# A hybrid decoder layer on one core: rounded three-part branch projections, 16-bit mask constants and a wider output product

**Profiler page.** The page is one execution under the profiler, slowest core; times in us unless marked ns, Lnnn a source line. Parts: engine busy times, 40 slices in busy tenths (PEclk is TensorE's granted clock), DMA queues, the critical chain, the costliest instruction groups (busy, mean ns, idle before and its releaser), DMA issues.

```text
span 1721.9 us, 44900 instructions
## 1 busy us (share of the span) xinstructions
PE 1650.2 (96%) x19072; PEld 905.3 (53%) x19072; DVE 560.3 (33%) x1351; ACT 420.2 (24%) x857; POOL 279.5 (16%) x353
## 2 busy tenths in 40 slices
PE   7999897799999989999999999999999999999996
PEld 5658896485588973343344344344334334434434
DVE  1448465651335553132132132122122213213212
ACT  3253333463123411121111111121111111111111
POOL 4000620100000020112212212121221221221211
PEclk9999999899999989999999999999999999999998
DMA  9850000301421289999999999999999999999983
GB/s 368 339 208 1 3 5 34 139 9 49 147 98 36 98 341 336 354 399 392 389 410 395 394 400 398 384 408 397 386 400 402 390 397 405 394 395 400 402 350 122
DMA packets 87472, 489.69 MB, mean 284 GB/s; under 512 B 15092, under 2 KB 17201, under 8 KB 34503
## 3 DMA queue, kind: packets, MB, share of 16 engines
q1 hardware_dynamic: 77260, 470.76, 68.7%
q0 software_dynamic: 7504, 16.80, 4.1%
q10 hardware_dynamic: 2636, 1.08, 0.3%
HBM read 478.61 MB, written 19.55 MB: 289 GB/s over the span
## 4 chain that ended last, share of the span: by engine, by line
PE 60%; issue 1%; DVE 1%; DMA 0%; ACT 0%; POOL 0%; POOLq 0%; DVEq 0%; ACTq 0%
PE bank L2151 37%; PE bank L2162 18%; PE bank L2142 1%; PE bank L2175 1%; PE bank L2163 1%; PE bank L2152 1%; DMA out_dram<-sb_x 0%; PE bank L2190 0%; PE bank L2185 0%; DVE sb_y L2373 0%; DVE sb_biased L2354 0%; POOL sb_bias L2309 0%; POOLq L2043 0%; ACT sb_bias L2253 0%; ACT sb_xT L2242 0%
## 5 line engine op out<-in xcount | busy, mean ns | idle before, releaser
L2151 PE MATMUL bank<-sb_w_raw,sb_xT 128*32 128x512 f32 x4608 | 668.1, 594 | 2.5 <-ACT sb_xT L2242 1.4
L2152 PE MATMUL bank<-sb_w_raw,sb_xT 128*32 128x512 f32 x1536 | 667.6, 594 | 0.0
L2151 PEld LDWEIGHTS bank<-sb_w_raw,sb_xT 128*32 128x32 f32 x4608 | 186.4, 110 | 449.7 <-issue 446.7
L2162 PE MATMUL bank<-sb_w_raw,sb_aT 128*32 128x256 f32 x4608 | 339.6, 381 | 2.1 <-DVE sb_aT L2351 2.1
L2163 PE MATMUL bank<-sb_w_raw,sb_aT 128*32 128x256 f32 x1536 | 339.2, 381 | 0.0
L2354 DVE TENSOR_TENSOR sb_biased<-bank,sb_bias 128x512 f32<-128x512 f32 x96 | 60.4, 685 | 610.2 <-PE bank L2152 537.2
L2162 PEld LDWEIGHTS bank<-sb_w_raw,sb_aT 128*32 128x32 f32 x4608 | 188.5, 110 | 131.6 <-DVE sb_y L2373 2.3
L2253 ACT COPY sb_bias<-sb_last_quarter 32x1536 f32<-32x1536 f32 x32 | 47.0, 1467 | 494.2 <-POOL sb_last_quarter L2310 494.1
L2163 PEld LDWEIGHTS bank<-sb_w_raw,sb_aT 128*32 128x32 f32 x1536 | 166.8, 110 | 0.0
L2152 PEld LDWEIGHTS bank<-sb_w_raw,sb_xT 128*32 128x32 f32 x1536 | 166.3, 110 | 0.0
L2305 POOL TENSOR_TENSOR sb_tick<-sb_ones 128x1 f32<-128x1 f32 x93 | 34.6, 372 | 573.1 <-DVE sb_y L2373 230.0
(11 more groups left out here) (477 smaller groups left out, 2169.5 us busy)
## 6 DMA issues: line engine op xcount, KB each, us to landing
sb_w_raw<-in_w_gate_up_dram SPq DMA_DIRECT2D x256, 1024.0 KB, 16.8
sb_w_raw<-in_w_down_dram SPq DMA_DIRECT2D x128, 1024.0 KB, 17.4
sb_ring<-in_w_in_dram SPq DMA_DIRECT2D x7, 2048.0 KB, 12.6
sb_x<-in_ada_w_dram SPq DMA_DIRECT2D x8, 1024.0 KB, 9.6
sb_mod<-in_ada_w_dram SPq DMA_DIRECT2D x8, 1024.0 KB, 8.2
sb_ring<-in_ada_w_dram SPq DMA_DIRECT2D x6, 1024.0 KB, 15.3
sb_x<-in_x_dram SPq DMA_DIRECT2D x2, 2048.0 KB, 9.7
sb_ring<-in_w_out_dram SPq DMA_DIRECT2D x2, 2048.0 KB, 7.9
```

The lines of the kernel that those rows point to most:

```text
L2151: te.matmul(up_bank[r][at, :], g.xT[:, k, at], g.w_raw[:, s, 512 * r:512 * r + 512], start=first, stop=last)
L2152: mm = te.matmul(up_bank[r][CAP:P, :], g.xT[:, k, STRIP * r:STRIP * r + STRIP], g.w_raw[:, s, 512 * G:2048], start=first, stop=last)
L2162: te.matmul(down_bank[j][at, 0:256], g.aT[:, k, at], g.w_raw[:, s, 1024 * r + 256 * j:1024 * r + 256 * j + 256], start=first, stop=last)
```

**Timings so far.**

| | us |
|---|---|
| median of 3 runs | 1727.34 (1726.8 to 1729.84) |
| the profiled execution | 1723.64 |
| its span in the trace | 1721.9 |
| attention units | 341.4 to 399 |
| branch products | 402.4 to 457.0 |
| gate products | 457.0 to 547.0 |
| output product, to the end of the block | 548.0 to 595.4 |
| routing, to the first expert product | 595.7 to 641.5 |
| experts, to the end | 641.5 to 1721.9 |

**Task.**

```
h      = adaLN1(RMSNorm(x), c)
o_a    = causal_attention(q, k, v) @ w_o_mla        # 512x512 @ 512x1024
o_b    = rwkv7(h) @ rwkv_w_o                        # 512x512 @ 512x1024
merged = sigmoid(h @ w_ga) * o_a + sigmoid(h @ w_gb) * o_b
x      = x + gate1(c) * (merged @ w_out)            # 512x1024 @ 1024x1024
x      = x + gate2(c) * MoE(adaLN2(RMSNorm(x), c))  # top 4 of 32 experts, f32 weights
```

**Patch.**

1. **Branch products.** `oT`, `yT` and the two weights are split into high and low parts, and each of the 16 tiles becomes 12 rounded products of 128 x 512 (8 with the high part of the activations, then 4 with the low part) in place of 4 f32 ones. ScalarE writes `oT` rounded at once, VectorE subtracts it from the banks that still hold it (`ol0` to `ol3`). ScalarE rounds `yT` (`yh`), VectorE subtracts (`yl`). The weight is split in 16 pieces of 128 columns, one for each tile: ScalarE `wh0` to `wh15`, into three buffers in turn, VectorE `wl0` to `wl15`, in place in the ring slot. The first three are split in the attention, behind units 25 to 27 of ScalarE and one unit later on VectorE. TensorE waits for `wl` j before tile j. The splits of p0 and p1 move among them.
2. **GpSimd** waits for tile `oa4` before it rounds the low part of h.
3. **Mask.** The identity and the mask are copied to bf16 by GpSimd among the constants at the kernel's start, and the mask product reads these.
4. **Output product.** 8 tiles of 128 x 512 in two column halves. The four last pieces are now four inner blocks by 512 columns: p8 and p9 for the first half, p10 and p11 for the second. The first half goes by inner blocks for all four tiles, the second does so for its first four inner blocks and then goes tile by tile. TensorE waits for all gate tiles to be read before it starts. VectorE's and ScalarE's splits of p9 stand between m3 and m4 and between s3 and s4. VectorE's steps are 512 wide, ScalarE's squares two of 256 for each tile.
5. The banks of the output stage's tiles start at bank 4 instead of 0.

```
+O_AHEAD = 3
+def branch_piece(g, j):
+    chunk, at = (OA, OB)[j // KD], slice(P * (j % KD), P * (j % KD) + P)
+    return slot(g, chunk)[:, :, at], g.o_hi[:, j % O_AHEAD, :, :], low_slot(g, chunk)[:, :, at]
+def branch_hi(g, sc, j):
+    raw, hi, _ = branch_piece(g, j)
+    return sc.copy(hi, raw)
+def branch_lo(g, ve, j):
+    raw, hi, lo = branch_piece(g, j)
+    return ve.tensor_tensor(lo, raw, hi.bitcast(F32), ALU.subtract)
...
+    step(pool.tensor_copy(g.causal_b[:, :], g.causal[:, :]))
+    step(pool.tensor_copy(g.ident_b[:, :], g.ident[:, :]))
...
-                te.matmul(bank[:, n - P:n], g.ident[:, :], g.causal[:, :], start=False, stop=True).then_inc(*pe(f"s{u}"))
+                te.matmul(bank[:, n - P:n], g.ident_b[:, :], g.causal_b[:, :], start=False, stop=True).then_inc(*pe(f"s{u}"))
...
+                if u in AHEAD_AT:
+                    sc.wait_ge(*chunk_loaded(g, OA))
+                    branch_hi(g, sc, AHEAD_AT.index(u)).then_inc(*act(f"wh{AHEAD_AT.index(u)}"))
...
-                    product(f"o{x}{i}", [(slot(g, o)[:, k, P * i:P * i + P], src[:, k, :]) for k in range(FT)])
+            for j in js:
...
+                if j >= O_AHEAD:
+                    te.wait_ge(*vec.at(f"wl{j}"))
...
+                for f in fs:
+                    te.matmul(bank[name][:, :], w_hi[:, f, :], hi[:, f, :], start=(f == 0), stop=False)
+                    te.matmul(bank[name][:, :], w_lo[:, f, :], hi[:, f, :], start=False, stop=False)
+                for f in fs:
+                    if j % KD == 0:
+                        te.wait_ge(*vec.at(f"ol{f}" if j == 0 else f"yl{f}"))
+                    mm = te.matmul(bank[name][:, :], w_hi[:, f, :], lo[:, f, :], start=False, stop=(f == FT - 1))
+                mm.then_inc(*pe(name))
...
+            po.wait_ge(*pe.at("oa4"))
...
+            for n in range(2):
                 for t in ts:
+                    freed(f"w{t}{n}")
+            te.wait_ge(*vec.at("p8"))
+            for k in ks:
+                if k == FT:
+                    te.wait_ge(*vec.at("p9"))
+                mm = rounded_sums(0, k, lambda: te.wait_ge(*act.at(f"m{k}")), lambda: te.wait_ge(*vec.at(f"s{k}")))
...
+            def weight_hi(j):
+                sc.wait_ge(*chunk_loaded(g, (OA, OB)[j // KD]))
+                sc.wait_ge(*pe.at(tiles[j - O_AHEAD]))
+                branch_hi(g, sc, j).then_inc(*act(f"wh{j}"))
+            for f in fs:
+                sc.copy(g.yT_hi[:, f, :], g.yT[:, f, :]).then_inc(*act(f"yh{f}"))
+            for i in ks:
                 branch(i)
+                weight_hi(i + O_AHEAD)
+                if i % 4 == 3:
+                    split_hi(i // 4)
+            for j in js[KD + O_AHEAD:]:
+                weight_hi(j)
...
+            for f in fs:
+                ve.tensor_tensor(g.oT_lo[:, f, :], g.ps[f][:, :], g.oT_hi[:, f, :].bitcast(F32), ALU.subtract).then_inc(*vec(f"ol{f}"))
+            weight_lo(O_AHEAD)
+            for f in fs:
+                ve.wait_ge(*act.at(f"yh{f}"))
+                ve.tensor_tensor(g.yT_lo[:, f, :], g.yT[:, f, :], g.yT_hi[:, f, :].bitcast(F32), ALU.subtract).then_inc(*vec(f"yl{f}"))
+            for j in js[O_AHEAD + 1:KD + O_AHEAD]:
+                weight_lo(j)
+                if j in (6, 10):
+                    split_lo(j // 4 - 1)
+            for i in ks:
                 branch(i)
+                if KD + O_AHEAD + i < len(js):
+                    weight_lo(KD + O_AHEAD + i)
...
-                    ve.tensor_tensor(g.gated[:, 0, 0:256], bank[name][:, 0:256], g.mod[:, 0, at], ALU.mult).then_inc(*vec(name))
+                    ve.tensor_tensor(g.gated[:, 0, :], bank[name][:, :], g.mod[:, 0, at], ALU.mult).then_inc(*vec(name))
```

More of the change, by code:

```diff
@@ L1206, in phase_mla @@
         SCALE = float(QK) ** -0.5
+        AHEAD_AT = [25 + i for i in range(O_AHEAD)]
         maxs, negs, sums = (g.stat[:, i, :] for i in range(3))
@@ L1478, in phase_output @@
-        pe = g.steps(ctx, "e_pe", tiles)
-        act = g.steps(ctx, "e_act", names("oa{}", 4) + ["p0"] + names("oa{}", 8)[4:] + ["p1"]
+        through = [f"g{x}{2 * i + 1}" for x in "ab" for i in range(4)] + ["w_k3", "w30"]
+        pe = g.steps(ctx, "e_pe", tiles[:-8] + ["w_k3"] + tiles[-8:])
+        js, fs = range(2 * KD), range(FT)
+        act = g.steps(ctx, "e_act", names("yh{}", FT) + [x for i in ks for x in [f"oa{i}", f"wh{i + O_AHEAD}"] + ([f"p{i // 4}"] if i % 4 == 3 else [])]
+                      + [f"wh{j}" for j in js[KD + O_AHEAD:]]
@@ L1483, in phase_output @@
         both = [x for i in ks[:-1] for x in ((f"gb{i}", f"m{i}") + ((f"p{6 + i // 2}",) if i % 2 else ()))] + ["s0", "gb7", "m7"]
[L1484 to L1486 removed]
+        evens = [x for n in range(2) for t in ts for x in ([f"w{t}{n}", f"x_w{t}{n}"] + (["p11"] if (t, n) == (3, 0) else []))]
@@ new lines, in phase_output @@
+        vec = g.steps(ctx, "e_vec", names("ol{}", FT) + [f"wl{O_AHEAD}"] + names("yl{}", FT) + [x for j in js[O_AHEAD + 1:KD + O_AHEAD] for x in [f"wl{j}"] + ([f"p{j // 4 - 1}"] if j in (6, 10) else [])]
+                      + [x for i in ks for x in [f"ob{i}"] + ([f"wl{KD + O_AHEAD + i}"] if O_AHEAD + i < KD else [])]
+                      + [x for i in range(4) for x in (f"ga{2 * i}", f"ga{2 * i + 1}", f"p{i + 2}")] + both + names("s{}", 8)[1:4] + ["p9"] + names("s{}", 8)[4:] + ["p10"] + evens)
@@ L1487, in phase_output, with wide @@
         block = ctx.enter_context(nc.Block())
-        bank = {n: g.ps[j % 8] for j, n in enumerate(tiles)}
+        bank = {n: g.ps[(j + 4) % 8] for j, n in enumerate(tiles)}
+        def wide(buf, b):
+            return buf[:, b, :, :].rearrange("p (k r) n -> p k (r n)", r=2)
         reader = {n: (act if n[0] == "g" or n[:2] == "oa" else vec) for n in tiles}
@@ L1547, in _ @@
+                lo_wait()
                 for t in ts:
                     at = slice(P * t, P * t + P)
-                    mm = te.matmul(bank[f"w{t}0"][:, 0:256], g.l_lo[:, k, at], w_hi, start=False, stop=(k == KD - 1))
-                    if k == KD - 1:
+                    mm = te.matmul(bank[f"w{t}{n}"][:, :], g.l_lo[:, k, at], w_hi, start=False, stop=(k == KD - 1))
+                    if n == 0 and k == KD - 1:
                         mm.then_inc(*pe(f"w{t}0"))
-            for n in range(1, 4):
-                te.wait_ge(*vec.at(f"p{8 + n}"))
-                w_hi, w_lo = g.g_hi[:, n % 2, :, :], g.g_lo[:, n % 2, :, :]
+                return mm
@@ new lines, in _ @@
+            te.wait_ge(*vec.at("p10"))
+            for k in range(FT):
+                rounded_sums(1, k, lambda: None, lambda: None)
+            te.wait_ge(*vec.at("p11"))
+            for t in ts:
+                at = slice(P * t, P * t + P)
+                for k in range(FT, KD):
+                    w_hi, w_lo = (wide(buf, 1)[:, k % FT, :] for buf in (g.g_hi, g.g_lo))
+                    te.matmul(bank[f"w{t}1"][:, :], g.l_hi[:, k, at], w_hi, start=False, stop=False)
+                    te.matmul(bank[f"w{t}1"][:, :], g.l_hi[:, k, at], w_lo, start=False, stop=False)
+                    mm = te.matmul(bank[f"w{t}1"][:, :], g.l_lo[:, k, at], w_hi, start=False, stop=(k == KD - 1))
+                mm.then_inc(*pe(f"w{t}1"))
@@ L1560, in piece_of, with parts_of @@
         def piece_of(n):
             chunk, half = pieces[n]
+            if chunk >= WOUT:
+                return slot(g, chunk)[:, FT * half:FT * half + FT, :]
             return slot(g, chunk)[:, :, 256 * half:256 * half + 256]
+        def parts_of(buf, n):
+            return wide(buf, n % 2) if pieces[n][0] >= WOUT else buf[:, n % 2, :, :]
         @block.gpsimd
```

106 lines of the change are left out of this document (52 added, 54 removed).

**Outcome.** Faster: a run takes 0.55% less time than it did.

Over eleven runs each, the median went from 1726.81 to 1717.32 us, a ratio of 0.9945 (95% interval 0.9929 to 0.9961): 9.5 us faster, between 6.7 and 12.3. The forecast was 1715.0 in a range of 1709 to 1721, and 12.3 us of gain. One run of the kernel before took 2447.29 us and is left out of the ratio. The time is within the range, but one of the three terms paid nothing. The profiled execution of the changed kernel took 1720.95 (span 1719.2), only 2.7 under the one of before, so the stages are told one by one.

The account below looks back on a forecast made before the run. TensorE was taken to bound the branch products, gates and late attention. Branch -9.5, mask -3.5 and output product +0.7 sum to -12.3 us, from 1727.34 to 1715.0; likeliest range 1712.5 to 1717.5, with rivals 1 to 3 1709 to 1721.

Parts of the forecast that it names:

- Branch products: Branch stage: 192 rounded products at the gates' step of 0.234 take 45.0 us instead of 54.6; term -9.5 us.
- the Trainium skill's four passes: Branch stage, alternative count: three single passes for an FP32 product's four would save 13.6 us instead of 9.6; chance 0.02.
- the two casts of 1.0 allowed for: Branch stage: GpSimd's moved casts hold VectorE's p0 and piece 7 by up to one 1.0 us cast each; cost 0.
- Output product: Output stage: later start +0.4, products -0.7, longer tail +1.0; term +0.7 us, between -0.5 and +2.7.
- Mask: Attention units: the bf16 mask product saves 3.5 us in all, ends 0 and 5.4.
- Four units run with the clock at 0.50: Attention's slow stretch: four units at 1.2 GHz, where the mask takes 0.42 us and 0.21 is saved in each.
- the load read from the value products: Late attention units: loading an f32 stationary operand leaves a 0.106 us step, so the mask saves only 0.115 a unit.
- the caveat on the 256-column units: Attention: VectorE's and ScalarE's way is nearly as long as TensorE's there, so 3.5 us is taken instead of 3.8.
- The first: Attention rival: mask not on the path, ScalarE and VectorE set the unit or early pieces eat the gain; 1718.5 us, chance 0.12.
- The fifth: Branch-stage rival: a wait for a piece lets the clock fall; 1733 us at seven slow tiles, 1756 at all 16; chance 0.04.
- The third: Branch-stage rival: pieces late at tiles 7, 8 and 11, 1.6 us each, VectorE held by casts, p0, p1; 1719.8 us, chance 0.09.
- the fourth: Experts rival: their transfers set their own time and hide the gain; 1721.1 us if half is lost, chance 0.04.

Follow-up runs that it names:

- the filled units with the bf16 mask: Attention units of the changed kernel with 18 products of ones added in two TensorE waits: 52.83 us; the run 1710.03 us, ratio 0.9917.
- the two filled kernels with the f32 mask: The same 18 products in the kernel before (1722.19 us, ratio 0.9981) and in the changed kernel with its mask in f32 (1711.92 us, ratio 0.9930).
- the work put back: Changed kernel, bf16 mask, plus one f32 product of ones in each of units 3 to 15, the wait unfilled: 1714.88 us, ratio 0.9938.
- the filled kernels: The kernel before and the changed kernel with bf16 mask, each with 18 products of ones in two TensorE waits: 1722.19 and 1710.03 us.

**Why the prediction was right, and where not.**

**Branch products: right.** Predicted 45.0 us and -9.5, measured 44.68 and -9.93. The step is 44.68 / 192 = 0.233 as in the gates, TensorE is busy 44.69 of 44.70, and nothing of it waits for a piece. The 13.6 that the Trainium skill's four passes for an FP32 product would have given (FP8 and Floating Point Precision, "TensorE Precision Notes") did not come: by the rows the f32 step of 0.853 is 3.7 rounded ones of 0.233. The estimate took a rounded product for a single pass.

The moved casts did meet the subtractions. GpSimd's timeline of the changed kernel, then VectorE's:

```profile
425.81 6.97 POOL L1637 CAST sb_h_lo_back<-sb_AR 128x1024 fp32r<-128x1024 f32 x4 [112.54 <-PE bank L1573]
```

```profile
425.87 3.13 DVE L1715 TENSOR_TENSOR sb_g_lo<-sb_ring,sb_g_hi 128x2048 fp32r<-128x2048 f32 x1 [1.11 <-ACT sb_g_hi L1648]
428.92 2.96 DVE L155 TENSOR_TENSOR sb_ring_r<-sb_ring,sb_o_hi 128x512 fp32r<-128x512 f32 x2
432.41 0.93 DVE L155 TENSOR_TENSOR sb_ring_r<-sb_ring,sb_o_hi 128x512 fp32r<-128x512 f32 x1 [0.52 <-ACT sb_o_hi L149]
...
437.00 2.29 DVE L1715 TENSOR_TENSOR sb_g_lo<-sb_ring,sb_g_hi 128x2048 fp32r<-128x2048 f32 x1 [1.11 <-ACT sb_g_hi L1648]
```

The casts take 6.97 in place of 3.99, the p0 subtraction 3.13 where the one of p1, as wide, takes 2.29 at 437, and the two pieces behind it 2.96 instead of about 1.2 (two of 0.61), the next one 0.93 instead of 0.69. VectorE loses some 0.8 + 1.7 + 0.2 = 2.7 us in all, more than the two casts of 1.0 allowed for; since no row of TensorE in the stage waits for it, the step's cost of 0 held.

**Output product: right.** +0.32 at the start and +0.22 for products and tail, +0.54 against +0.7. The start came 0.3 later, as was said for the wait for the last sigmoid; the row above names a VectorE step of the same moment as the end of the wait, but TensorE's list has no wait for that step there.

**Mask: the step that failed is "Four units run with the clock at 0.50", taken as it stood in the trace of before.** The sum priced each unit and left the length of the slow stretch alone. At full clock the mask does gain: 2.88 by the traces, near the 3.5. Its parts were off in both directions. A late unit saves the whole 0.16, not 0.115: in the changed kernel's late unit the mask steps 397.53 - 397.47 = 0.06, and the transposes behind it still take 0.44, so the load read from the value products does not come back. An early unit saves 0.02, as the caveat on the 256-column units said, but more strongly.

What ate it is the clock. TensorE waits for the first exponential, 1.66 us with the f32 mask and 1.88 or 1.89 with the bf16 mask (three lighter mask products stand ahead of the wait), and then the clock falls. The wait in the kernel before:

```profile
344.65 0.48 PE L1283 MATMUL bank<-sb_ident,sb_AR 128*128 128x128 f32 x1 [1.66 <-ACT sb_AR L1377]
```

With the f32 mask it is back after 6.8 us in both traces that were taken, with the bf16 mask after 13.6, 13.7, 17.1 and 27.3. The slow stretch cost the kernel before 57.95 - 55.71 = 2.2 us; with the bf16 mask it cost 3.6 (56.43), 3.8 (56.58), 5.4 (58.20) and 9.9 (62.77), 5.7 in the mean, each against the filled units with the bf16 mask (52.83). One of the four is the kernel before with the bf16 mask alone; that the rest of it differs matters little, since the two filled kernels with the f32 mask agree on 55.71. So the mask saves 2.9 and pays back 5.7 - 2.2 = 3.5. Either the longer wait or the lighter units could be why the clock comes back later; the work put back, with a wait of 1.89, a bf16 mask and a stretch of 6.8, speaks for the units, in one trace and by the mean clock of its six runs. The link of bf16 mask and longer stretch rests on four traces against two and on the mean clocks.

Put together: -9.9 + 0.5 and nothing for the mask is -9.4, against 9.5 measured. Restored clock: -9.9 + 0.5 - 2.9 = -12.3, against 11.0 to 12.2 between the filled kernels, and the forecast's 12.3. That the time fell within the range all the same, and even into its likeliest part (up to 1717.5), is no merit of the mask's term: the branch makes up three quarters of the sum, and a mask worth nothing costs only 3.5.

**The rivals.** The first (the mask not on the path, 1718.5) has the nearest time, though its reason is wrong for the late units, and the early pieces cost nothing: the last block of eight units takes 22.30 with them and 22.29 in the kernel before with the bf16 mask, which has none. The fifth named the right mechanism in the wrong place: the clock is full in the whole branch stage, and the wait that lets it fall lies where the earlier trace rows already showed 0.50. It also asked for waits over 2 us; here the clock fell behind 1.66 and 1.89. The third did not occur, nor the fourth: the experts' length stays inside its scatter, and what was saved in the branch shows in the run's time. The first weights were asked for at 598.06 instead of 599.21, 1.15 earlier and not 12, since in this pair the launch and the units gave back 4.28 + 4.82:

```profile
598.06 2.52 SPq L1812 DMA_DIRECT2D sb_w_raw<-in_w_gate_up_dram  x4
```

**What to carry to other kernels.**

Where a stage holds a stretch at the lower granted clock, its length is an outcome of the work in it and not a constant: price a lighter TensorE step at full clock, and then ask again how long the stretch will be. A few filling products in the one wait that starts it can be worth more than the step itself. And take a step's cost from the same kind of product elsewhere in the kernel: the branch term came out within 0.4 us from the gates' step alone.

**What the runs showed of the hardware.**

- A wait of TensorE of 1.66 to 1.89 us ahead of the first probabilities was followed by 6.8 to 27.3 us at 1.2 GHz in all seven traces that had it, with TensorE busy nearly throughout; eight products in that wait took the stretch away in every trace that had them (five).
- The same kernel, run again, had this stretch at 27.3, 17.1 and 13.7 us, so a single profile of it misprices the units by up to 6 us.
- A wait need not be followed by a slow stretch: the one of 2.34 us ahead of the last transposes was in seven traces and was not in two, and behind one of 2.89 us at the attention's start, in one trace, the clock stayed full.
- A 128x128 f32 transpose load adds nothing behind a bf16 product of 0.06 us (four transposes take 0.44, and 0.43 behind the f32 mask), though eight f32 products of 64 columns in a row step 0.106.
